# Two mixing products spread in parts over the last pair's norm and gate

## The chip, the cores and the metric

The kernel runs on one core of one Trainium2 chip. Its time is the device time of one launch in microseconds (us). Before the change three runs took 1109.98, 1111.24 and 1112.87 us; the median is 1111.24. Engine names are those of the profile: PE is TensorE (PEld its weight loads), DVE is VectorE, ACT is ScalarE, POOL is GpSimd, SP is SyncE, which here issues all DMAs.

## The reference, cut to what matters

Two blocks run one after the other on 512 tokens of width 1024, all in float32. The first (attention beside a convolution) ends long before the place of the change. The second is

```python
h = rms_norm_2(x, norm_mix_g)
mix, q_mem = rwkv7_time_mix(h, ...)              # 12 heads of 64: a gated delta rule over the tokens
mem_out = memory_cross_attention(q_mem, ...)     # 4 heads of 64 over 256 memory tokens
x = x + jnp.concatenate([mix, mem_out], axis=-1) @ w_out      # the mixing products
u = rms_norm_2(x, norm_ffn_g) @ w_ff1            # 1024 -> 4096
x = x + jnp.square(jax.nn.relu(u)) @ w_ff2       # 4096 -> 1024
```

and `rwkv7_time_mix` ends, for each head, with the scan, a norm and a gate:

```python
y = delta_rule_scan(r_h, heads(decay), k_h, v_h, -kk, kk * a_h)
y = (y - mean) * rsqrt(var + GN_EPS) * lnx_g + lnx_b         # over the 64 features of a head
return (y + bonus) * g, q_mem
```

## The kernel before, in words

**Tiles.** Activations lie feature-major: a tile is 128 features by 512 tokens. The 12 heads go as 6 pairs of heads, p = 0 to 5, one tile each; the two tiles of the memory attention are the seventh and eighth. All eight tiles are `CAT` ("mixed" in the profile). Each of the eight mixing products mix0 to mix7 makes one output tile out of all eight tiles of `CAT`.

**Large products in three matmuls.** The large weight products don't use full float32 matmuls. Each operand is split into a high half, rounded to fp32r, and a low half, the rest; a tile's product is high x high, high x low and low x high: three matmuls, L809 to L811 in `split_product`. For a weight block (128 x 1024) ScalarE makes the high half (`weights_high`, L1538) and VectorE the low one (`weights_low`, L1942). For a tile of `CAT` ScalarE makes `CATH` (`mixed_high`, L1832) and VectorE `CATL` (`mixed_low`, L2324). `CAT_ORDER` is the order of the tiles in a product: 0, 1, 2, 3, 4, 6, 7, 5; tile 5, of the last pair, comes last. Small products (`one`, L819) are full float32.

**The last pair.** For each pair TensorE builds the inverse of a triangular matrix in five levels (b = 2, 4, 8, 16, 32), solves with it, and then walks the chain: six steps of state, n = 1 to 6. Each is a small matmul (`next_state`, L1295) followed by VectorE's step (`scaled_sum`, L1886, 128 x 64), and by the state's product with the queries (`from_state`, L1286); the last of these is for chunk 7. Then VectorE adds the result into `CAT[p]` (L2451). The norm is: TensorE's mean (`gn_mean`), VectorE's centring (`gn_centre`), ScalarE's squares (`gn_squares`, L1781), TensorE's variance (`gn_square`), ScalarE's logarithm and exponential (`gn_rstd`, L1460 and L1462), VectorE's two steps (`gn_finish`); then TensorE's gate product (`gate_low_rank`) and VectorE's multiplication (`gate`, L2318). For pairs 0 to 4 all this lies in the levels of the next pair. For pair 5 nothing of the kind follows, and the three products stand alone behind the chain. Beside the levels and the chain of pair 5 lie eight units of memory attention (`memory_unit`: scores, row maxima, exponentials, division, turning, values).

**The order of work.** Each engine runs its own list, written out by hand, in order; semaphores tie the lists together. Before the change `mixed_high` for tiles 0 to 4 stands on ScalarE between the steps of the chain; the high half of mix0's weights comes after the chain; on VectorE the low halves of the first three tiles and of mix0's weights come behind `gn_centre`, those of the other five behind `gate`. TensorE runs mean, variance and gate of pair 5 one after the other, then mix0 to mix7 whole, with a wait for each tile in mix0 alone.

**Weights.** SyncE loads blocks of 512 KB in the order of `BLOCKS` into a ring of six buffers. While the pairs run, blocks alternate between buffers 0 and 1, and buffers 2 to 5 hold the split halves of the pairs' weights (`pair_weights_high`, `pair_weights_low`, two of each). The last blocks of that kind are the two query blocks qm0 and qm1. From mix0 on all six buffers take raw blocks, and the split halves go to another place (`weights_high`, `weights_low`, two of each), over what the pairs used. Ahead of mix0's load SyncE waits for qm1's product, then issues the reload of the saved residual (2 MB, L724).

**PSUM.** `psum_order` lists every product with its bank; before, mix0 to mix7 take the next bank in rotation.

Of the kernel before, what the change touches and what calls it, by code (L numbers as in the profile page):

```python
# [87 lines left out]
MU_STEPS = (1, 2, 3, 4)  # L88
ROTATE_7 = -1
# [71 lines left out]
VALUES_ROOM = RING + 5  # L161
EARLY_BLOCKS, EARLY_ROOMS = 2 * DK + len(EARLY), 9
# [3 lines left out]
SLOT += [n % 2 for n in range(len(PAIR_BLOCKS))]  # L166
# [46 lines left out]
def psum_order():  # L213
# [76 lines left out]
    for p in range(NP):  # L290
# [43 lines left out]
        if p + 2 < NP:  # L334
            aside(f"kks_{p + 2}")
        elif not final:
            aside("hs9")
    for n, x in enumerate(("gm", "gv", "gg")):
        o.append((f"{x}_{NP - 1}", 1, n % 2))
    rotation[0] = None  # L340
    add(*(f"mix{m}" for m in range(DK)))
# [46 lines left out]
def build(nc, small, tables, xT, ctxT, memT, weights, saved, outT):  # L388
    plan = psum_plan()
    with ExitStack() as ctx:  # L390
# [253 lines left out]
        def group(q):  # L644
            return sum(q >= SPLIT_AT[n] for n in ("out0", "wdad", "mix0"))
# [46 lines left out]
        def _(sp):  # L692
# [6 lines left out]
            for b, name in enumerate(BLOCKS):  # L699
# [19 lines left out]
                if b == BLOCK_AT["mix0"]:  # L719


                    sp.wait_ge(*is_full("qm1"))
                    sp.wait_ge(x_saved, 16 * DK)
                    sp.dma_start(X[:], saved).then_inc(x_in, 16)  # L724
                if BEFORE[b] is not None:

                    before = last_product(BLOCKS[BEFORE[b]])
                    if before in SPLIT_AT and BLOCKS[BEFORE[b]] not in ("k", "v"):

                        sp.wait_ge(w_low, SPLIT_AT[before] + 1)  # L730
                    elif before is None:
                        mod_seen += 1
                        sp.wait_ge(mod_block_used, mod_seen)
                    else:
                        sp.wait_ge(*is_full(before))
# [29 lines left out]
        def _(pe):  # L765
# [648 lines left out]
            for step in (gn_mean, gn_square, gate_low_rank):  # L1414
                step(NP - 1)

            def mixed_tile(n, k):
                pe.wait_ge(cat_low, n + 1)
# [4 lines left out]
            for m in range(DK):  # L1423
                full_inc(split_product(f"mix{m}", take(f"mix{m}"), lambda k: CATH[:, k, :], lambda k: CATL[:, k, :],
                                       order=CAT_ORDER, each=mixed_tile if m == 0 else None), f"mix{m}")
# [22 lines left out]
        def _(act):  # L1448
# [336 lines left out]

            pair_start(0)
# [7 lines left out]
            for p in range(NP):  # L1794
# [6 lines left out]
                for b in LEVELS:  # L1801
                    if b == LEVELS[3] and p + 1 < NP:
                        copy_out(f"mv_{p}", TAM[:, :, :, C:2 * C],
                                 src=bank(f"mv_{p}").rearrange("p (h c t) -> p c h t", c=G, h=HEADS))
                    if p and b == LEVELS[0]:
                        gn_squares(p - 1)
                    if p and b == LEVELS[1]:
                        gn_rstd(p - 1)
                    if p == NP - 1:
                        memory_unit(MU_AMID.get(LEVELS.index(b)))  # L1810
                        if b == LEVELS[2]:
                            copy_out(f"mv_{p}", TAM[:, :, :, C:2 * C],
                                     src=bank(f"mv_{p}").rearrange("p (h c t) -> p c h t", c=G, h=HEADS))
                        memory_unit(MU_BEHIND.get(LEVELS.index(b)))
                    if p + 1 < NP and b == LEVELS[1]:
                        pair_values(p + 1)
                if p + 2 < NP:
                    pair_start(p + 2)
                for h in range(HEADS):
# [11 lines left out]
            def mixed_high(k):  # L1831
                act.activation(CATH[:, k, :], CAT[:, k, :], ACT.Copy).then_inc(cat_high, 1)  # L1832


            act.wait_ge(*is_free(f"gr_{NP - 2}"))
            for n in range(len(CHAIN)):
                if n < len(MU_STEPS):
                    memory_unit(MU_CHAIN + n)
                if n < NP - 1:
                    act.wait_ge(*is_free(f"gg_{n}"))  # L1840
                    mixed_high(n)
            weights_high(SPLIT_AT["mix0"])
            gn_squares(NP - 1)
            gn_rstd(NP - 1)
            for j in range(2):
                act.wait_ge(*is_free(f"mo{j}"))
                mixed_high(NP + j)
            act.wait_ge(*is_free(f"gg_{NP - 1}"))
            mixed_high(CAT_ORDER[-1])
            for q in range(SPLIT_AT["mix0"], len(SPLIT)):  # L1850

# [16 lines left out]
                if q + 1 < len(SPLIT):  # L1868
# [4 lines left out]
        def _(vec):  # L1873
# [472 lines left out]
            for p in range(NP):  # L2346
# [69 lines left out]
                else:  # L2416
                    memory_unit(MU_SOLVE)
# [10 lines left out]
                for n in CHAIN:  # L2428
# [5 lines left out]
                    if p == NP - 2 and n == G:  # L2434
                        memory_queries(0)
                    if p + 2 < NP:
# [17 lines left out]
                elif p + 1 < NP:  # L2454
                    memory_queries(1)
            gn_centre(NP - 1)
            for n in range(3):
                mixed_low(n)
            weights_low(SPLIT_AT["mix0"])
            gn_finish(NP - 1)  # L2460
            gate(NP - 1)
            memory_heads(1)
            for n in range(3, DK - 1):
                mixed_low(n)
            mixed_low(DK - 1)

            vec.wait_ge(x_in, 16)
            for q in range(SPLIT_AT["mix0"], len(SPLIT) + 1):
# [28 lines left out]
                if q + 1 < len(SPLIT):  # L2497
# [164 lines left out]
```

## Time and profile before

| | |
|---|---|
| Profiled execution: its own time, its span | 1111.37 us, 1109.6 us |
| Mean granted TensorE clock over the span | 0.995 |
| PE busy | 1064.8 us, 96% |
| PEld busy | 830.4 us, 75% |
| DVE busy | 643.0 us, 58% |
| ACT busy | 442.0 us, 40% |
| Share of PE, DVE, ACT in the chain of work that ended last | 80%, 11%, 4% |
| DMA | 94.98 MB, 86 GB/s in the mean |

The busy shares are means over stages with different limits; the stretch that matters here is some 60 us long, from 655 to 715 us of the span. A granted clock of 1.00 is 2.4 GHz, 0.50 is 1.2 GHz. In the timeline, matmuls are pipelined and overlap: the pace of a row of matmuls is the distance of their starts, not their durations. A number in square brackets is the idle time of that engine before the instruction, and what ended it.

### The profile page before, as it was taken

What the parts mean: (1) busy time and instruction counts of PE and PEld (TensorE: products, weight loads), DVE (VectorE), ACT (ScalarE), POOL (GpSimd) and SP (SyncE); (2) the same over time, 40 slices, a digit from 0 to 9 for tenths busy, and PEclk for the clock granted to TensorE, in tenths of its full rate; (3) what the DMA queues carried; (4) which work ended last, traced back from release to release, by engine and by line L of the source; (5) the groups of instructions that cost most, each with busy time, mean ns of one, the idle gap of its engine ahead of it and who ended that gap; (6) DMA issues with size and microseconds to landing.
All of it is one profiled execution on the core that took longest, in us unless ns stands there. A gap on an engine that the chain in (4) does not pass through costs nothing.

```text
span 1109.6 us, 22545 instructions
## 1 busy us (share of the span) xinstructions
PE 1064.8 (96%) x9836; PEld 830.4 (75%) x9836; DVE 643.0 (58%) x996; ACT 442.0 (40%) x716; POOL 12.6 (1%) x14
## 2 busy tenths in 40 slices
PE   8999998898999999999999999899999999999998
PEld 6777775766787777767767767587888888888887
DVE  4569899846467675848576746655443323444322
ACT  5354554667425543333424134443333112334111
POOL 0000000000000000000000000000000000000000
PEclk9999999999999999999999999999999999999999
DMA  9812224000522210110110040122323223333330
GB/s 362 348 57 95 73 85 166 2 1 1 190 95 78 75 40 21 41 40 22 40 31 30 3 191 3 58 95 89 94 91 108 95 95 95 95 95 94 96 105 29
DMA packets 26161, 94.98 MB, mean 86 GB/s; under 512 B 2897, under 2 KB 3153, under 8 KB 25553
## 3 DMA queue, kind: packets, MB, share of 16 engines
q1 hardware_dynamic: 26064, 93.54, 24.8%
q8 instruction: 79, 1.29, 0.5%
q14 instruction: 18, 0.14, 0.0%
HBM read 89.34 MB, written 4.19 MB: 84 GB/s over the span
## 4 chain that ended last, share of the span: by engine, by line
PE 80%; DVE 11%; ACT 4%; issue 3%; DMA 1%; SPq 1%; POOL 0%; DVEq 0%; ACTq 0%
PE psum L809 20%; PE psum L811 19%; PE psum L810 19%; PE psum L819 4%; DVE work L1886 3%; PE psum L1203 3%; PE psum L993 2%; PE psum L950 2%; DMA ring<-weights 1%; PE psum L1216 1%; PE psum L1029 1%; PE psum L1275 1%; PE psum L1252 1%; PE psum L1171 1%; DVE small_temps L2073 1%
## 5 line engine op out<-in xcount | busy, mean ns | idle before, releaser
L1942 DVE TENSOR_TENSOR weights_low<-ring,weights_high 128x1024 fp32r<-128x1024 f32 x72 | 88.3, 1226 | 75.1 <-ACT weights_high L1538 75.1
L1538 ACT ACTIVATE weights_high<-ring 128x1024 fp32r<-128x1024 f32 x72 | 75.8, 1053 | 129.5 <-PE psum L811 127.6
L809 PE MATMUL psum<-normed_high,weights_high 128*128 128x512 f32 x256 | 101.5, 397 | 0.1
L811 PE MATMUL psum<-normed_high,weights_low 128*128 128x512 f32 x256 | 101.1, 395 | 0.0
L810 PE MATMUL psum<-normed_low,weights_high 128*128 128x512 f32 x256 | 101.1, 395 | 0.0
L810 PE MATMUL psum<-hidden_low,weights_high 128*128 128x512 f32 x256 | 99.6, 389 | 0.0
L811 PE MATMUL psum<-hidden_high,weights_low 128*128 128x512 f32 x256 | 99.6, 389 | 0.0
L809 PE MATMUL psum<-hidden_high,weights_high 128*128 128x512 f32 x256 | 99.6, 389 | 0.0
L1508 ACT ACTIVATE work<-psum 128x384 f32<-128x384 f32 (+1 forms) x116 | 57.0, 541 | 70.6 <-PE psum L950 25.6
L1886 DVE SCALAR_TENSOR_TENSOR work<-work,small_sb 128x512 f32<-128x512 f32 x116 | 80.0, 746 | 0.1
L809 PE MATMUL psum<-pair_normed_high,pair_weights_high 128*128 128x512 f32 x176 | 76.8, 436 | 0.8 <-DVE normed_low L1946 0.8
L810 PE MATMUL psum<-normed_low,pair_weights_high 128*128 128x512 f32 x176 | 69.0, 392 | 0.0
L811 PE MATMUL psum<-pair_normed_high,pair_weights_low 128*128 128x512 f32 x176 | 69.0, 392 | 0.0
L1865 ACT ACTIVATE work<-work 128x512 f32<-128x512 f32 x32 | 20.2, 633 | 105.3 <-DVE work L1883 105.3
L809 PE MATMUL psum<-normed_high,in_weights_high 128*128 128x512 f32 x144 | 59.8, 415 | 1.9 <-DVE in_weights_low L1942 1.9
L809 PEld LDWEIGHTS psum<-normed_high,weights_high 128*128 128x128 f32 x256 | 48.1, 188 | 12.1 <-issue 0.8
L810 PEld LDWEIGHTS psum<-normed_low,weights_high 128*128 128x128 f32 x256 | 48.1, 188 | 11.6 <-issue 0.2
L811 PE MATMUL psum<-normed_high,in_weights_low 128*128 128x512 f32 x144 | 56.8, 394 | 0.0
L810 PE MATMUL psum<-normed_low,in_weights_high 128*128 128x512 f32 x144 | 56.8, 394 | 0.0
L811 PEld LDWEIGHTS psum<-normed_high,weights_low 128*128 128x128 f32 x256 | 48.1, 188 | 11.5
L811 PEld LDWEIGHTS psum<-hidden_high,weights_low 128*128 128x128 f32 x256 | 48.1, 188 | 10.1
L810 PEld LDWEIGHTS psum<-hidden_low,weights_high 128*128 128x128 f32 x256 | 48.1, 188 | 10.0
(281 smaller groups left out, 2106.4 us busy)
## 6 DMA issues: line engine op xcount, KB each, us to landing
ring<-weights SPq DMA_DIRECT2D x135, 512.0 KB, 3.6
work<-weights SPq DMA_DIRECT2D x10, 512.0 KB, 13.1
residual<-xT SPq DMA_DIRECT2D x4, 512.0 KB, 6.1
mixed<-weights SPq DMA_DIRECT2D x4, 512.0 KB, 7.1
residual_saved<-residual SPq DMA_DIRECT2D x8, 256.0 KB, 4.5
residual<-residual_saved SPq DMA_DIRECT2D x1, 2048.0 KB, 9.0
outT<-residual SPq DMA_DIRECT2D x8, 256.0 KB, 3.2
tables_sb<-tables SPq DMA_DIRECT2D x1, 1280.0 KB, 13.4
```

Of the source, the lines that this page charges most:

```text
L809: pe.matmul(out, wh, high(k), start=first and n == 0, stop=False)
L810: pe.matmul(out, wh, low(k), start=False, stop=False)
L811: ins = pe.matmul(out, wl, high(k), start=False, stop=last and n == len(order) - 1)
L819: full_inc(pe.matmul(take(name, w), stationary, moving, start=True, stop=True), name)
L950: last = pe.transpose(out[:, t * P:(t + 1) * P], src[:, t * P:(t + 1) * P], tab("ident"))
L993: ins = pe.matmul(outs["beside"], weight, src, start=k == 0, stop=k == CK - 1)
L1203: ins = pe.matmul(out[rows(q), c, :], NT[rows(1 - q), h, c, :], XN[rows(1 - q), h, c, :], start=True, stop=True)
L1508: free_inc(act.activation(out, bank(name, w) if src is None else src, ACT.Copy), name)
L1538: act.activation(wsplit(q)[0], room_of(b), ACT.Copy).then_inc(w_high, 1)
L1865: act.activation(FS[:, t, :], FS[:, t, :], ACT.Square).then_inc(h_relu, 1)
L1886: return vec.scalar_tensor_tensor(out=out, in0=a, scalar=scalar, in1=b, op0=op, op1=ALU.add)
L1942: vec.tensor_tensor(low, room_of(b), high.bitcast(F32), ALU.subtract).then_inc(w_low, 1)
```

## The change

The first two mixing products are taken apart. Their weights are split as if they were two more query blocks: loaded into ring buffers 0 and 1, halves in the buffers of qm0 and qm1. The high halves are made on ScalarE in the level with b = 8 of the last pair, the low ones on VectorE ahead of the last pair's solve. The high halves of tiles 0 to 3 move to the same place on ScalarE, that of tile 4 to the end of the levels; the low halves of tiles 0 to 3 move into the chain on VectorE, behind the state steps 2 (tile 0), 3 (tiles 1 and 2) and 4 (tile 3). The other low halves, the copy of the second memory tile and the weights of mix2 and mix3 get new places around the norm. TensorE runs six matmuls of mix0, the mean, nine of mix0, the variance, six of mix0, the gate product, 21 of mix1, then the last tile of mix0 and of mix1. The blocks mix2 and mix3 also go through ring buffers 0 and 1, and mix4 to mix7 may be loaded only when mix1 is done, because their buffers hold the halves of mix0 and mix1. All mixing products wait tile by tile. Matmuls, splits and loads are the same in number.

```diff
+MIXED_AT = {2: [0], 3: [1, 2], 4: [3]}
+PAIR_MIX = 2
-SLOT += [n % 2 for n in range(len(PAIR_BLOCKS))]
+SLOT += [n % 2 for n in range(len(PAIR_BLOCKS) + PAIR_MIX + 2)]
...
+    o.append(("mix0", 1, 5))
     for n, x in enumerate(("gm", "gv", "gg")):
         o.append((f"{x}_{NP - 1}", 1, n % 2))
+    o.append(("mix1", 1, 4))
+    for n in range(DK - PAIR_MIX):
+        o.append((f"mix{PAIR_MIX + n}", 1, (0, 1, 2, 3, 6, 7)[n]))
     rotation[0] = None
-    add(*(f"mix{m}" for m in range(DK)))
...
-            return sum(q >= SPLIT_AT[n] for n in ("out0", "wdad", "mix0"))
+            return sum(q >= SPLIT_AT[n] for n in ("out0", "wdad", f"mix{PAIR_MIX}"))
...
@@ SyncE
-                if b == BLOCK_AT["mix0"]:
+                if name == f"mix{PAIR_MIX}":
                     sp.wait_ge(*is_full("qm1"))
                     sp.wait_ge(x_saved, 16 * DK)
                     sp.dma_start(X[:], saved).then_inc(x_in, 16)
+                if name == f"mix{PAIR_MIX + 2}":
+                    sp.wait_ge(*is_full(f"mix{PAIR_MIX - 1}"))
...
@@ TensorE
-            for step in (gn_mean, gn_square, gate_low_rank):
-                step(NP - 1)
             def mixed_tile(n, k):
-                pe.wait_ge(cat_low, n + 1)
+                pe.wait_ge(cat_low, CAT_ORDER.index(k) + 1)
+            def mixed_part(m, lo, hi):
+                out = bank(f"mix{m}") if lo else take(f"mix{m}")
+                ins = split_product(f"mix{m}", out, lambda k: CATH[:, k, :], lambda k: CATL[:, k, :],
+                                    order=CAT_ORDER[lo:hi], first=lo == 0, last=hi == DK, each=mixed_tile)
+                if hi == DK:
+                    full_inc(ins, f"mix{m}")
+            mixed_part(0, 0, 2)
+            gn_mean(NP - 1)
+            mixed_part(0, 2, 5)
+            gn_square(NP - 1)
+            mixed_part(0, 5, DK - 1)
+            gate_low_rank(NP - 1)
+            mixed_part(1, 0, DK - 1)
+            mixed_part(0, DK - 1, DK)
+            mixed_part(1, DK - 1, DK)
...
-            for m in range(DK):
-                full_inc(split_product(f"mix{m}", ...), f"mix{m}")
+            for m in range(PAIR_MIX, DK):
+                mixed_part(m, 0, DK)
...
@@ ScalarE, level b = 8 of the last pair
+                            for m in range(PAIR_MIX):
+                                weights_high(SPLIT_AT[f"mix{m}"])
+                            act.wait_ge(*is_free(f"gr_{NP - 2}"))
+                            for n in range(NP - 2):
+                                act.wait_ge(*is_free(f"gg_{n}"))
+                                mixed_high(n)
@@ ScalarE, behind the levels of the last pair
+                if p == NP - 1:
+                    act.wait_ge(*is_free(f"gg_{NP - 2}"))
+                    mixed_high(NP - 2)
@@ ScalarE, the chain of the last pair and behind it
-            for n in range(len(CHAIN)):
-                if n < len(MU_STEPS):
-                    memory_unit(MU_CHAIN + n)
-                if n < NP - 1:
-                    act.wait_ge(*is_free(f"gg_{n}"))
-                    mixed_high(n)
-            weights_high(SPLIT_AT["mix0"])
-            gn_squares(NP - 1)
-            gn_rstd(NP - 1)
+            for n in range(len(MU_STEPS)):
+                memory_unit(MU_CHAIN + n)
             for j in range(2):
                 act.wait_ge(*is_free(f"mo{j}"))
                 mixed_high(NP + j)
+            gn_squares(NP - 1)
+            weights_high(SPLIT_AT[f"mix{PAIR_MIX}"])
+            gn_rstd(NP - 1)
             act.wait_ge(*is_free(f"gg_{NP - 1}"))
             mixed_high(CAT_ORDER[-1])
+            weights_high(SPLIT_AT[f"mix{PAIR_MIX + 1}"])
...
-                if q + 1 < len(SPLIT):
+                if SPLIT_AT[f"mix{PAIR_MIX + 1}"] <= q < len(SPLIT) - 1:
                     weights_high(q + 1)
@@ VectorE, ahead of the last pair's solve
+                    for m in range(PAIR_MIX):
+                        weights_low(SPLIT_AT[f"mix{m}"])
                     memory_unit(MU_SOLVE)
@@ VectorE, behind a state step
+                    if p == NP - 1 and n in MIXED_AT:
+                        if n == min(MIXED_AT):
+                            vec.wait_ge(*is_full(f"yu_{p}"))
+                        for k in MIXED_AT[n]:
+                            mixed_low(k)
@@ VectorE, behind the chain
+            mixed_low(4)
+            memory_heads(1)
             gn_centre(NP - 1)
-            for n in range(3):
-                mixed_low(n)
-            weights_low(SPLIT_AT["mix0"])
+            mixed_low(5)
+            mixed_low(6)
+            weights_low(SPLIT_AT[f"mix{PAIR_MIX}"])
             gn_finish(NP - 1)
             gate(NP - 1)
-            memory_heads(1)
-            for n in range(3, DK - 1):
-                mixed_low(n)
             mixed_low(DK - 1)
+            weights_low(SPLIT_AT[f"mix{PAIR_MIX + 1}"])
...
-                if q + 1 < len(SPLIT):
+                if SPLIT_AT[f"mix{PAIR_MIX + 1}"] <= q < len(SPLIT) - 1:
                     weights_low(q + 1)
```

## Rows read from the trace of the kernel before

**Rows 1.** Windows: stretch, length, PE PEld DVE ACT POOL busy, clock, DMA share, GB/s

```profile
654.00:664.00 10.00, 8.65 (x148) 6.20 (x149) 7.82 (x17) 4.66 (x13) 0.00 (x0) 0.89 0.91 370
...
697.50:699.90 2.40, 1.47 (x28) 0.92 (x24) 0.85 (x3) 0.50 (x1) 0.00 (x0) 1.00 0.00 0
699.90:703.30 3.40, 1.12 (x2) 0.30 (x2) 2.08 (x4) 1.69 (x2) 0.00 (x0) 0.93 0.00 0
703.30:706.10 2.80, 2.78 (x4) 1.20 (x5) 2.24 (x3) 0.64 (x2) 0.00 (x0) 0.50 0.00 0
...
800.00:900.00 100.00, 100.00 (x438) 82.05 (x437) 38.53 (x41) 29.41 (x36) 0.00 (x0) 1.00 0.30 95
```

**Rows 2.** Timeline of PE behind the chain: start, duration, instruction, [idle before]

```profile
699.52 0.33 PE L1286 MATMUL psum<-work 64*64 64x64 f32 x4 [0.30 <-DVE work L1886]
700.75 1.12 PE L819 MATMUL psum<-mixed,tables_sb 128*128 128x512 f32 x2 [0.89 <-DVE mixed L2451]
703.32 2.07 PE L819 MATMUL psum<-head_squares,tables_sb 128*128 128x512 f32 x2 [1.45 <-ACT head_squares L1781]
...
711.04 0.39 PE L809 MATMUL psum<-mixed_high,weights_high 128*128 128x512 f32 x1
...
713.08 0.39 PE L809 MATMUL psum<-mixed_high,weights_high 128*128 128x512 f32 x1
...
719.40 0.39 PE L809 MATMUL psum<-mixed_high,weights_high 128*128 128x512 f32 x1
```

**Rows 3.** Timeline of PE where a small product stands between large ones

```profile
757.63 1.02 PE L819 MATMUL psum<-work,tables_sb 128*128 128x512 f32 x2
...
758.72 0.39 PE L810 MATMUL psum<-normed_low,weights_high 128*128 128x512 f32 x1
```

**Rows 4.** Timeline of DVE: state steps 3, 4 and 5, and low halves

```profile
696.73 0.28 DVE L1886 SCALAR_TENSOR_TENSOR work<-psum,small_temps,work 128x64 f32<-128x64 f32 x1 [1.26 <-PE psum L1295]
697.70 0.28 DVE L1886 SCALAR_TENSOR_TENSOR work<-psum,small_temps,work 128x64 f32<-128x64 f32 x1 [0.68 <-PE psum L1295]
698.44 0.28 DVE L1886 SCALAR_TENSOR_TENSOR work<-psum,small_temps,work 128x64 f32<-128x64 f32 x1 [0.46 <-PE psum L1295]
...
702.52 1.89 DVE L2324 TENSOR_TENSOR mixed_low<-mixed,mixed_high 128x512 fp32r<-128x512 f32 x3
...
709.50 3.09 DVE L2324 TENSOR_TENSOR mixed_low<-mixed,mixed_high 128x512 fp32r<-128x512 f32 x5
```

**Rows 5.** Timeline of DVE and ACT in the last pair's norm

```profile
701.91 0.69 DVE L1886 SCALAR_TENSOR_TENSOR mixed<-psum,mixed 128x512 f32<-128x512 f32 x1 [1.22 <-PE psum L819]
...
702.63 0.63 ACT L1781 ACTIVATE head_squares<-mixed 128x512 f32<-128x512 f32 x1 [1.65 <-DVE mixed L1886]
...
705.43 0.60 ACT L1460 ACTIVATE head_rstd<-psum 128x512 f32<-128x512 f32 x1 [2.16 <-PE psum L819]
...
706.72 0.75 DVE L1883 SCALAR_TENSOR_TENSOR mixed<-mixed,small_sb,head_rstd 128x512 f32<-128x512 f32 x1 [1.18 <-ACT head_rstd L1462]
...
708.29 0.69 DVE L2318 TENSOR_TENSOR mixed<-psum,mixed 128x512 f32<-128x512 f32 x1
```

**Rows 6.** The tile `ring` from 645 to 760 us: ns min/median/max, and landings

```profile
L1538 ACT ACTIVATE weights_high<-ring x10: 1043/1044/1057, 699.9 to 754.1; 128x1024 fp32r<-128x1024 f32 x10
L1942 DVE TENSOR_TENSOR weights_low<-ring,weights_high x10: 1219/1226/1228, 704.3 to 755.5; 128x1024 fp32r<-128x1024 f32 x10
...
DMA to landing us min/median/max: 3.4/4.0/13.3
```

**Rows 7.** Timeline of ACT and DVE in the levels, the solve and the chain

```profile
679.03 0.47 ACT L1623 ACTIVATE work<-psum,small_temps 128x256 f32<-128x256 f32 x1 [5.43 <-DVE small_temps L2073]
...
685.22 0.60 ACT L1508 ACTIVATE work<-psum 128x512 f32<-128x512 f32 x1 [1.49 <-PE psum L1252]
...
686.71 0.76 DVE L2073 TENSOR_REDUCE small_temps<-psum 128x1 f32<-128x256 f32 x2 [2.42 <-PE psum L819]
...
696.34 1.66 ACT L1832 ACTIVATE mixed_high<-mixed 128x512 fp32r<-128x512 f32 x3
```

More of the change, by code:

```diff
@@ L1413, in _ @@
                 from_state(p, NC - 1)
-            for step in (gn_mean, gn_square, gate_low_rank):
-                step(NP - 1)
             def mixed_tile(n, k):
-                pe.wait_ge(cat_low, n + 1)
+                pe.wait_ge(cat_low, CAT_ORDER.index(k) + 1)
[14 more added lines that the diff above has]
+            mixed_part(1, DK - 1, DK)
             def normed_tile(n, k):
                 pe.wait_ge(u_low, 2 * DK + n + 1)
-            for m in range(DK):
-                full_inc(split_product(f"mix{m}", take(f"mix{m}"), lambda k: CATH[:, k, :], lambda k: CATL[:, k, :],
-                                       order=CAT_ORDER, each=mixed_tile if m == 0 else None), f"mix{m}")
+            for m in range(PAIR_MIX, DK):
+                mixed_part(m, 0, DK)
             for h in range(HALVES):
@@ L1784, in gn_rstd, with mixed_high @@
                 rms(f"gv_{p}", HR[:, 1, :], S, 1.0 / DH, GN_EPS, gn_rs)
+            def mixed_high(k):
+                act.activation(CATH[:, k, :], CAT[:, k, :], ACT.Copy).then_inc(cat_high, 1)
             pair_start(0)
@@ L1829, in _ @@
                     head_norm("qm1")
-            def mixed_high(k):
-                act.activation(CATH[:, k, :], CAT[:, k, :], ACT.Copy).then_inc(cat_high, 1)
-            act.wait_ge(*is_free(f"gr_{NP - 2}"))
-            for n in range(len(CHAIN)):
-                if n < len(MU_STEPS):
-                    memory_unit(MU_CHAIN + n)
-                if n < NP - 1:
-                    act.wait_ge(*is_free(f"gg_{n}"))
-                    mixed_high(n)
-            weights_high(SPLIT_AT["mix0"])
-            gn_squares(NP - 1)
-            gn_rstd(NP - 1)
+            for n in range(len(MU_STEPS)):
+                memory_unit(MU_CHAIN + n)
             for j in range(2):
```

## The prediction

> **What bounds the kernel now.** I read the windows view first, stage by stage. From the first block of the feed-forward part to the end TensorE has no idle time: the stretch from 800 to 900 us is busy for 100.00 of 100 us, at full clock [rows 1]. So what is saved before that point comes off the end, and what is lost there is added. The hole is just ahead of the mixing products: in 697.50:699.90 TensorE is busy for 1.47 of 2.40 us, in 699.90:703.30 for 1.12 of 3.40, and in 703.30:706.10 it runs at a granted clock of 0.50, the 1.2 GHz level [rows 1]. Next I read TensorE's timeline there. The chain's last products end at 699.52 + 0.33 = 699.85, the mean of the last pair's norm starts at 700.75, its variance at 703.32, and the first matmul of mix2 at 719.40 [rows 2]. From 699.85 to 719.40 are 19.55 us, and in them TensorE does two mixing products and three small ones (mean, variance, gate).
>
> **What that work needs.** A mixing product is 8 tiles of 3 matmuls. Nine of them take 713.08 - 711.04 = 2.04 us, 0.227 each, and that is inside mix0, which already waits tile by tile, so the waits that the change adds to mix2 to mix7 cost nothing where the tile is there [rows 2]. 48 x 0.227 = 10.88. The price of a small product between such matmuls is seen in the feed-forward part: it starts at 757.63, and the second large matmul behind it at 758.72; 1.09 less 0.23 for the first is 0.86 [rows 3]. 3 x 0.86 = 2.58. Together 13.46. The stretch takes 19.55, so 6.09 us are waits and half clock. TensorE's work is the same after the change; it stands in the order 6 matmuls, mean, 9, variance, 6, gate, 21, 6. If nothing waits, all 6.09 come back.
>
> **What the chain pays.** Four low halves of tiles (`mixed_low`) now stand on VectorE between the last pair's state steps. Three of them in a row take 1.89 us and five 3.09, so a further one costs 0.60 and a single one lasts 0.69: neighbours overlap by 0.09 [rows 4]. The one after state step 2 has a free gap of 1.26 before step 3 [rows 4] and costs nothing. After step 3 (696.73, 0.28 long) two stand: the next operation can start at 696.73 + 0.19 + 2 x 0.60 = 698.12, and step 4 was at 697.70: 0.42 late. From there TensorE waits on every step (period 698.44 - 697.70 = 0.74 [rows 4]). After step 4 one stands: 0.19 + 0.60 = 0.79 against the period of 0.74: 0.05 more. I take 0.47; the bounds are 0, if TensorE had set step 4 anyway, and 4 x 0.60 = 2.40, if no gap covered any. Behind the delayed steps are queued VectorE's addition of the last state's product and the whole norm, so all of it moves.
>
> The Trainium skill, page "VectorE: DVE Perf Modes", section "The DRAIN you can't avoid", has a rule against this: the next operation does not start until the pipeline of the one before is empty. By it the operations would not overlap, step 4 would start at 698.39, step 5 another 0.23 late, 0.92 in all, and the time would be 0.45 us longer. The overlap of 0.09 in the row says otherwise for this form.
>
> **Which waits could end last in the new order.** The chain now ends at 699.85 + 0.47 = 700.32. The first 6 matmuls run to 701.68. The mean needs VectorE's addition, which released it 0.90 after the chain's end before [rows 2], at 701.22: no wait. It starts at 701.68; VectorE's centring began 1.16 after the mean's start (701.91 - 700.75), ScalarE's squares 0.72 after that, the variance 0.69 after that [rows 2, 5]: 704.25. TensorE comes to it at 701.68 + 0.86 + 2.04 = 704.58: no wait, by 0.33. The variance's result reaches ScalarE 1.16 later, at 705.74 (it was 2.11 before, 703.32 to 705.43, at half clock [rows 2, 5]); VectorE's finish follows 1.29 later (705.43 to 706.72), the gate 1.57 after that [rows 5]: 708.60, and the gate's product is out by then (6 matmuls to 706.80, product to 707.66). High and low half of the last tile follow with a hop of about 0.7 each, so TensorE may use it near 710.7. It wants it after 21 more matmuls, at 712.43. Slack 1.7; even with the norm's own old length from mean to gate, 708.29 - 700.75 = 7.54 [rows 2, 5], the tile would be there at 711.7. What VectorE does between fits: tile 4's low half and the copy of the second memory tile after the addition (to 702.5, centring at 702.84), two low halves, then mix2's low weights, 1.23 [rows 6], from 705.3 to 706.5, before the finish at 707.03. If that cover went, the finish slips by up to 1.2, inside the slack of 1.7. mix3's split ends near 712.3 and is wanted at 719.3.
>
> **What moves forward.** On ScalarE the high halves of mix0 and mix1, 2 x 1.04 [rows 6], and of four tiles, 4 x 0.55 (1.66 for three), together 4.3 us, go into the level with b = 8, where ScalarE then sat idle for 5.43 before 679.03; the fifth tile's 0.55 goes into an idle 1.49 before 685.22 [rows 7]. Cost nothing; without cover up to 4.3. On VectorE the two low weight halves (2 x 1.23 less one overlap of 0.09, 2.37) go before the row maxima at 686.71, where it sat idle for 2.42 [rows 7]. It fits with 0.05 to spare; without cover 2.4. On SyncE the residual's reload stays behind qm1. mix0 and mix1 are loaded earlier, into the ring's first two buffers, and mix2 and mix3 when VectorE has split those (near 686). New is the wait ahead of mix4: SyncE holds mix4 to mix7 and everything behind them until mix1's last matmul, near 713.8. mix4 must be split by mix3's end, 713.8 + 2 x 5.44 = 724.7; ScalarE 1.04 and VectorE 1.23 [rows 6] with hops need 2.4, so it must land by 722.3, 8.5 us after its issue. Landings between 645 and 760 us are 4.0 us in the median, 3.4 at least and 13.3 at most [rows 6], the longest in a burst of six blocks behind the 2 MB residual. I take 4.0, the row nearest to a burst without that transfer: no cost. At 13.3 the stall would be 4.8.
>
> **The sum.** 6.09 - 0.47 = 5.6, less 0.1, my estimate for the starts of eight parts instead of two products: 5.5. The profiled execution itself took 1111.37 (span 1109.6 and 1.8 around it), 0.1 over the median of 1111.24, so both give the same: 1111.4 - 5.5 = 1105.9.
>
> **The rivals.**
> *The clock falls under the dense part.* Before, it fell after the thin stretch and stayed at 0.50 for about 3.3 us (0.93 over 3.4 us, then 0.50 over 2.8 [rows 1]), doubling the variance product (2.07 against 1.12 [rows 2]). The chain's end stays as thin as it was, and in 654.00:664.00 TensorE was busy 8.65 of 10 us and the mean clock was still 0.89 [rows 1], so a fall needs no large hole. If it comes after 700.3 it hits dense matmuls: 3.3 us at half speed lose 1.65. Gain 3.85, time 1107.5. Against it: the holes of 0.89 and 1.45 us in that place [rows 2] are filled. The Trainium skill, page "TensorE: Matmul & The Clock Gate", section "What's actually happening", says that the throttled state is the default and activity releases it; by that rule alone the fuller order keeps 2.4 GHz and this rival is void, while the row 654.00:664.00 shows a fall under work.
> *mix4 comes late.* If its landing takes what the longest did, 13.3, TensorE stalls 4.8 us before mix4: gain 0.7, time 1110.7. It begins to cost at 8.5. For it speaks that six loads are released within one wait; against it that nothing as large as the residual stands before them.
> *Slower: the work moved forward isn't covered.* ScalarE's 4.3 us end at about 677.9, 1.1 before the exponentials of memory unit 4; VectorE's 2.37 have 0.05. If one of ScalarE's new waits (the loaded buffers, gates 0 to 3) were met late, by over 1.1, the block slides into the exponentials, then into the last level and, with VectorE's block behind it, into the solve. Uncovered in full it is 4.3 + 2.4, and the chain's bound 2.4: 9.1 against 6.1 gained, 1114.4. It decides from 3.6 us beyond the cover on. Against it: those waits are for events of earlier pairs.
>
> **Numbers.** Forecast 0.70 (1105.9, itself 1104.8 to 1107.0), clock 0.15 (1107.5), mix4 late 0.10 (1106 to 1110.7), slower 0.05 (up to 1114.4). 0.3% is 3.3 us, about what a measurement of this kernel tells from no change, so faster means under 1107.9. Faster: 0.69 + 0.08 + 0.02 = 0.79; slower 0.04; the rest, 0.17, the same. Low end: all 6.09 back and 0.7 of scatter (three runs lie within 2.9), 1104.6; high end 1109, with the worst half of the late landing and the slower case left out.
>
> **What would show it.** From the chain's last product to mix2's first matmul 14 us instead of 19.55, without a wait of TensorE over 0.3 and with the granted clock at 1.00; state step 4 about 0.4 later behind step 3 and the others at the old period; no idle time before mix4; VectorE's row maxima of unit 6 still within 2.5 us of the last level. I am wrong if the clock shows 0.50 in the mixing products, if TensorE waits for the split of mix2 or mix4, or if the feed-forward part, counted from its first matmul, is longer.

## The result and the profile after

The changed kernel takes 1104.6 us (median of 4, 1103.33 to 1105.43), the kernel before, run beside it, 1110.61 (median of 4, 1109.83 to 1112.87): ratio 0.9942, interval 0.9925 to 0.9959. The four runs of before are the three known ones and a fourth of 1109.83. The changed kernel is faster by 6.0 us (4.6 to 8.3 by the interval), where 5.5 were forecast; the time itself was forecast at 1105.9.

The profiled execution of after took 1104.59 us (span 1102.8, mean clock 0.998), 6.8 us less than that of before. From the page of after, the first line of the busy times and the shares of the chain that ended last:

```profile
PE 1061.6 (96%) x9836; PEld 829.5 (75%) x9836; DVE 642.7 (58%) x996; ACT 442.1 (40%) x716; POOL 12.6 (1%) x14
...
PE 81%; DVE 10%; ACT 4%; issue 3%; DMA 1%; SPq 1%; POOL 0%; DVEq 0%; ACTq 0%
```

TensorE has the same 96% and a point more of the chain; nothing in these two lines tells where 6.8 us went. The windows view does. These are the stretches of after that answer to [rows 1], with the same columns:

```profile
654.00:664.00 10.00, 8.65 (x156) 6.17 (x156) 8.14 (x18) 4.84 (x13) 0.00 (x0) 1.00 0.15 63
...
698.90:703.00 4.10, 4.10 (x16) 3.03 (x17) 3.53 (x6) 1.54 (x3) 0.00 (x0) 1.00 0.00 0
703.00:708.00 5.00, 5.00 (x20) 3.42 (x19) 3.67 (x5) 2.00 (x4) 0.00 (x0) 1.00 0.00 0
708.00:712.60 4.60, 4.60 (x21) 3.74 (x20) 2.32 (x3) 1.49 (x2) 0.00 (x0) 1.00 0.01 4
```

From the chain's end on TensorE is busy without a gap, at full clock. The first row shows something else: 654 to 664 us has the same 8.65 us of work as before, and the clock there is 1.00 where it was 0.89. TensorE's instructions there are not touched by the change; the DMA share differs, 0.15 instead of 0.91, since loads were moved. The timeline of TensorE in after, answering to [rows 2]:

```profile
698.54 0.33 PE L1294 MATMUL psum<-work 64*64 64x64 f32 x4 [0.30 <-DVE work L1915]
698.80 0.50 PE L817 MATMUL psum<-mixed_high,pair_weights_high 128*128 128x512 f32 x1
...
700.30 1.02 PE L827 MATMUL psum<-mixed,tables_sb 128*128 128x512 f32 x2
700.76 0.79 PE L817 MATMUL psum<-mixed_high,pair_weights_high 128*128 128x512 f32 x1
701.39 0.39 PE L818 MATMUL psum<-mixed_low,pair_weights_high 128*128 128x512 f32 x1
...
703.25 1.02 PE L827 MATMUL psum<-head_squares,tables_sb 128*128 128x512 f32 x2
...
712.62 0.39 PE L817 MATMUL psum<-mixed_high,weights_high 128*128 128x512 f32 x1
```

Chain end (698.54 + 0.33 = 698.87) to mix2 (712.62): 13.75 us, against 19.55. The holes of 0.89 and 1.45 us [rows 2] are gone, no row from 698.80 to 712.62 has an idle time in brackets, and the variance product takes 1.02 instead of 2.07. The small product's price (from 700.30 to the second large matmul behind it at 701.39 less 0.23) is 0.86, as read from [rows 3]. A third hole of before, inside mix0, is gone too. There TensorE waited for the low half of tile 3:

```profile
710.24 0.50 PE L809 MATMUL psum<-mixed_high,weights_high 128*128 128x512 f32 x1 [1.41 <-DVE mixed_low L2324]
```

On VectorE in after, the state steps (answering to [rows 4]) and the norm ([rows 5]):

```profile
695.26 0.28 DVE L1915 SCALAR_TENSOR_TENSOR work<-psum,small_temps,work 128x64 f32<-128x64 f32 x1 [0.67 <-PE psum L1303]
695.47 1.28 DVE L2353 TENSOR_TENSOR mixed_low<-mixed,mixed_high 128x512 fp32r<-128x512 f32 x2
696.67 0.28 DVE L1915 SCALAR_TENSOR_TENSOR work<-psum,small_temps,work 128x64 f32<-128x64 f32 x1
696.86 0.68 DVE L2353 TENSOR_TENSOR mixed_low<-mixed,mixed_high 128x512 fp32r<-128x512 f32 x1
697.46 0.28 DVE L1915 SCALAR_TENSOR_TENSOR work<-psum,small_temps,work 128x64 f32<-128x64 f32 x1
698.20 0.28 DVE L1915 SCALAR_TENSOR_TENSOR work<-psum,small_temps,work 128x64 f32<-128x64 f32 x1 [0.46 <-PE psum L1303]
...
701.36 0.69 DVE L1915 SCALAR_TENSOR_TENSOR mixed<-psum,mixed 128x512 f32<-128x512 f32 x1 [0.46 <-PE psum L827]
...
705.60 0.75 DVE L1912 SCALAR_TENSOR_TENSOR mixed<-mixed,small_sb,head_rstd 128x512 f32<-128x512 f32 x1 [0.68 <-ACT head_rstd L1485]
...
708.57 0.69 DVE L2353 TENSOR_TENSOR mixed_low<-mixed,mixed_high 128x512 fp32r<-128x512 f32 x1 [0.70 <-ACT mixed_high L1810]
```

Steps 3 to 6 start at 695.26, 696.67, 697.46 and 698.20: 1.41, 0.79, 0.74, so 2.94 us. Before they took 0.97 and twice 0.74 [rows 4], 2.46 unrounded. The chain pays 0.48. The last tile's low half ends at 709.26, ahead of its first reader.

The work moved forward found its cover. ScalarE in after, in the level with b = 8, where it sat idle for 5.43 us before [rows 7]:

```profile
672.02 2.00 ACT L1561 ACTIVATE pair_weights_high<-ring 128x1024 fp32r<-128x1024 f32 x2
673.91 2.18 ACT L1810 ACTIVATE mixed_high<-mixed 128x512 fp32r<-128x512 f32 x4
677.56 0.47 ACT L1646 ACTIVATE work<-psum,small_temps 128x256 f32<-128x256 f32 x1 [1.47 <-DVE small_temps L2102]
```

1.47 us of the gap are left. VectorE's second low weight half ends at 685.09 and its row maximum follows at 685.24, still waiting 0.15 for TensorE. The weights view of `ring` says "3.3/3.6/7.7" for minimum, median and maximum landing ([rows 6] had 3.4/4.0/13.3); mix4 starts without a wait. Behind mix2 nothing changed: from its first matmul to TensorE's last are 386.63 us in both traces (719.40 to 1106.03, 712.62 to 1099.25).

So the pair of profiles adds up: 5.80 from the stretch, less 0.48 in the chain, and 1.46 us more from between 658 and 667, where before's clock fell and after's did not: 6.78 of 1111.37 - 1104.59 = 6.78. That last term was the first thing to test.

### The profile page after: what moved, and what is told of

Read it like the earlier page. It is cut to its first block, busy times and chain, and to the rows that moved or that the text cites. A ratio compares the mean times of both kernels' runs of the same rounds, so it can differ in the third digit from the quotient of the medians.

```text
span 1102.8 us, 22559 instructions
## 1 busy us (share of the span) xinstructions
PE 1061.6 (96%) x9836; PEld 829.5 (75%) x9836; DVE 642.7 (58%) x996; ACT 442.1 (40%) x716; POOL 12.6 (1%) x14
## 4 chain that ended last, share of the span: by engine, by line
PE 81%; DVE 10%; ACT 4%; issue 3%; DMA 1%; SPq 1%; POOL 0%; DVEq 0%; ACTq 0%
PE psum L817 20%; PE psum L818 19%; PE psum L819 19%; PE psum L827 4%; DVE work L1915 3%; PE psum L1211 3%; PE psum L1001 2%; PE psum L958 2%; DMA ring<-weights 1%; PE psum L1224 1%; PE psum L1037 1%; PE psum L1283 1%; PE psum L1260 1%; PE psum L1179 1%; DVE small_temps L2102 1%
## 5 line engine op out<-in xcount | busy, mean ns | idle before, releaser
L1971 DVE TENSOR_TENSOR weights_low<-ring,weights_high 128x1024 fp32r<-128x1024 f32 x70 | 85.8, 1225 | 75.4 <-ACT weights_high L1561 75.4
L817 PEld LDWEIGHTS psum<-hidden_high,weights_high 128*128 128x128 f32 x256 | 48.1, 188 | 10.0
```

What stands on the lines that cost most here:

```text
L817: pe.matmul(out, wh, high(k), start=first and n == 0, stop=False)
L1971: vec.tensor_tensor(low, room_of(b), high.bitcast(F32), ALU.subtract).then_inc(w_low, 1)
```

## Experiments

Where kernels ran beside the same runs of before, those had a median of 1110.46 us (25 runs, 1108.72 to 1114.06) for the first group, 1110.33 (15 runs) for the second and 1111.56 (17 runs) for the third. The groups ran on three different chips. "The stretch" below is always the one from the end of the chain's last product to mix2's first matmul.

**Both kernels again: is the 1.46 us the change's?**

> The kernel before, unchanged, run again. Two theories of the 1.5 us that the changed kernel's profile gained between 658 and 665 us, where nothing but loads was moved: there the kernel before showed a granted clock of 0.50 for 3.3 us and the changed one 1.00. Theory A, chance: TensorE's activity is the same and thin in that place, and whether the clock falls differs from one execution to the next; then some executions of the kernel before show a mean clock of 0.997 instead of 0.995 and are 1.5 us shorter, and this profile may show 1.00 in 661:665. Theory B, the kernel's own: the burst of 5 MB of loads that ran there (or another thing fixed by the program) makes it fall; then every execution shows 0.50 there, and a mean clock of 0.995. Time 1110.6 by both.

> The changed kernel, unchanged, run again: 1104.6. Theory A: some executions show one more fall of the clock (mean clock 0.997 instead of 0.998) and are 1.5 us longer. Theory B: none does in that place, all stay at 0.998.

Measured: before 1111.17 us (ratio 1.0005, 0.9996 to 1.0015), after 1104.71 (1103.94 to 1104.92; ratio 0.9945, 0.9928 to 0.9962). Two executions of after at a mean clock of 0.997 took 1104.92 and 1104.86 us, two at 0.998 took 1104.57 and 1103.94: a difference in the sense of theory A, but smaller than its 1.5. Windows of before_again, then of after_again:

```profile
660.00:680.00 20.00, 18.61 (x444) 13.39 (x444) 13.73 (x39) 8.04 (x26) 0.00 (x0) 0.92 0.16 65
700.00:720.00 20.00, 17.10 (x55) 10.88 (x56) 13.75 (x19) 7.49 (x11) 0.00 (x0) 0.83 0.18 56
```

```profile
655.00:659.00 4.00, 2.65 (x32) 1.42 (x28) 3.11 (x7) 1.17 (x3) 0.00 (x0) 1.00 0.00 0
659.00:663.00 4.00, 4.00 (x80) 2.90 (x81) 1.77 (x6) 1.13 (x4) 0.00 (x0) 0.57 0.02 4
```

After has the fall at 659 us too, in another execution, and it costs the same there: from 658.80 to 667.61 us TensorE takes 8.81 us for what takes 7.30 in after (659.99 to 667.29). With DMA share 0.02 the fall doesn't need the loads. So the 1.46 us can't be booked to the change. Whether the fall is as frequent in both kernels isn't shown: where nothing fills the idle stretch ahead of it, it is in 2 of 3 traces with the loads of before and in 2 of 7 with those of after. The second row of before_again matters more: 0.83 over 20 us is 6.8 us at 1.2 GHz, twice what the profiled execution of before showed there. Its stretch from the chain's end to mix2 took 20.20 us instead of 19.55.

**The order alone: TensorE's order undone, all splits left early.**

```diff
...
-            mixed_part(0, 0, 2)
             gn_mean(NP - 1)
-            mixed_part(0, 2, 5)
             gn_square(NP - 1)
-            mixed_part(0, 5, DK - 1)
             gate_low_rank(NP - 1)
+            mixed_part(0, 0, DK - 1)
             mixed_part(1, 0, DK - 1)
```

> The changed kernel with TensorE's order undone alone: mean, variance and gate product one after the other, then 7 tiles of mix0, 7 of mix1, the last tile of both. Early splits, low halves in the chain and loads stay. My theory (the holes around the norm's products were the cost): from the chain's last product, mean at +0.90, variance at +3.47, gate product done at +5.2 at full clock, 42 matmuls 9.5, six more 1.4: mix2 starts at +16.1 instead of +13.75, 1106.9; if the clock falls in the holes again, variance and gate last twice as long, +1.7: 1108.6. Rival (it was the late split and the late tiles behind the norm that cost, and the spread adds nothing): within 0.5 of 1104.6.

Measured: 1110.28 us (ratio 1.0, 0.9988 to 1.0012). In this order the early splits bring nothing that the time shows. TensorE's timeline and windows:

```profile
701.13 1.15 PE L827 MATMUL psum<-mixed,tables_sb 128*128 128x512 f32 x2 [0.89 <-DVE mixed L2485]
703.73 2.07 PE L827 MATMUL psum<-head_squares,tables_sb 128*128 128x512 f32 x2 [1.45 <-ACT head_squares L1802]
...
719.21 0.39 PE L817 MATMUL psum<-mixed_high,weights_high 128*128 128x512 f32 x1
```

```profile
702.00:709.00 7.00, 5.55 (x10) 2.85 (x10) 5.19 (x8) 3.43 (x5) 0.00 (x0) 0.51 0.00 0
```

The two holes are back, with the lengths of [rows 2], and over them nearly 7 us at 1.2 GHz, the last third now under dense mixing products. The stretch takes 18.97 us. What the early splits saved the clock took again; the next two runs show how much that was. I had expected 1108.6 with a fall of the old length.

**The clock's share of it: dummy matmuls in the holes.** Two 128x512 f32 matmuls, whose result nobody reads, one ahead of the mean and one ahead of the variance; once in the kernel before, once in order_behind. The lines are those of order_filler, without the wait that frees their bank; before_filler uses another bank.

```diff
...
+            def filler():
+                pe.matmul(psum[:, 6 * S:7 * S], tab("heads"), CAT[:, 0, :], start=True, stop=True)
+            filler()
             gn_mean(NP - 1)
+            filler()
             gn_square(NP - 1)
```

> The kernel before with two full float32 matmuls of 128x512, whose results nobody reads, put on TensorE: one between the chain and the mean, one between the mean and the variance. They fill the holes without doing useful work. If the clock falls because of those holes, it now stays at 1.00, the variance product lasts 1.1 instead of 2.07 and everything behind it comes 1.0 earlier: 1109.6. Rival: the clock falls all the same (the chain itself is thin enough): 1110.6 to 1110.9.

> The changed kernel with TensorE's order undone (mean, variance, gate product in a row, mix0 and mix1 behind them), and with two full float32 matmuls of 128x512 whose results nobody reads, one ahead of the mean and one between mean and variance. Undoing the order alone gave 1110.28, with 18.97 us from the chain's last product to mix2 and the clock at 0.50 for 6 us of them. If the clock is what lies between that and my 16.1, the two fillers keep it at 1.00 and the stretch is near 16.2: about 1107.0. If the holes as such cost it (the norm's chain ends last anyway), it stays at 18 to 19: 1110.

Measured: before_filler 1109.6 us (ratio 0.9994, 0.998 to 1.0009), the number expected, though the interval holds 1; in its trace the clock stays at 1.00 in the stretch, which still takes 18.62 us (698.07 to 716.69). The waits that are left are one for the squares and two for low halves (of weights, then of a tile):

```profile
697.74 0.33 PE L1286 MATMUL psum<-work 64*64 64x64 f32 x4 [0.30 <-DVE work L1893]
...
701.53 1.13 PE L819 MATMUL psum<-head_squares,tables_sb 128*128 128x512 f32 x2 [0.58 <-ACT head_squares L1788]
...
704.01 0.47 PE L809 MATMUL psum<-mixed_high,weights_high 128*128 128x512 f32 x1 [0.50 <-DVE weights_low L1949]
...
707.50 0.50 PE L809 MATMUL psum<-mixed_high,weights_high 128*128 128x512 f32 x1 [1.20 <-DVE mixed_low L2331]
...
716.69 0.39 PE L809 MATMUL psum<-mixed_high,weights_high 128*128 128x512 f32 x1
```

order_filler 1106.81 (ratio 0.9973, 0.9963 to 0.9983). Its windows where order_behind had 0.51, then the ends of its stretch:

```profile
698.00:702.00 4.00, 3.41 (x11) 1.38 (x12) 3.53 (x6) 1.54 (x3) 0.00 (x0) 1.00 0.00 0
702.00:709.00 7.00, 7.00 (x28) 5.00 (x28) 5.23 (x7) 3.48 (x5) 0.00 (x0) 1.00 0.01 2
```

```profile
697.98 0.33 PE L1294 MATMUL psum<-work 64*64 64x64 f32 x4 [0.30 <-DVE work L1920]
...
714.78 0.40 PE L817 MATMUL psum<-mixed_high,weights_high 128*128 128x512 f32 x1
```

Work that computes nothing makes the kernel 3.5 us faster (1110.28 to 1106.81; the intervals of the ratios don't overlap). Not all of that lies in the stretch: it goes from 18.97 to 16.47 us, 2.50 shorter. From there to the 13.75 of after are 2.72 more, the overlap of real work with the norm. So between order_behind and after the clock and the overlap are about equal.

For the change itself the traces, one execution each, give another split. At full clock the stretch is 18.62 us with the order and the splits of before, 16.47 with the early splits and 13.75 with the spread. Of the 5.80 us between before and after the clock is then 0.93 (19.55 less 18.62), the early splits 2.15 and the spread 2.72. The early splits do count, once the clock holds; their price is the 0.48 us in the chain.

**The load of mix4: SyncE's wait one product later.**

```diff
-                    sp.wait_ge(*is_full(f"mix{PAIR_MIX - 1}"))
+                    sp.wait_ge(*is_full(f"mix{PAIR_MIX}"))
```

> The changed kernel with SyncE's wait ahead of mix4 put 5.44 us later, to the end of mix2 instead of mix1. My price for that wait was zero, with mix4 wanted 8.5 us after its issue. Issue near 718.3 then, and mix4's split is wanted at 723.5. If the six blocks that are released together land one after the other, mix4 is there 3.3 us later, at 721.6, its split takes 2.4 more: a stall of 0.5, 1105.2. If they land together, 7.7 us later (the longest landing of the changed kernel there): a stall of 4.9, 1109.5.

Measured: 1105.31 us (ratio 0.9956, 0.9943 to 0.9968). The first block lands long before the last (3.4 us at least and 7.4 at most for the loads between 700 and 740 us), as in the first theory. ScalarE and TensorE in its trace:

```profile
721.51 1.06 ACT L1561 ACTIVATE weights_high<-ring 128x1024 fp32r<-128x1024 f32 x1 [1.51 <-DMA ring<-weights]
```

```profile
724.09 0.47 PE L817 MATMUL psum<-mixed_high,weights_high 128*128 128x512 f32 x1 [0.66 <-DVE weights_low L1971]
```

Issued at 718.02, the first of the burst is there at 721.51, 3.5 us later, and TensorE waits 0.66 us for it. In after the same load goes out 5.2 us earlier (712.8), so its reserve is 4.5 us.

**The chain's 0.48: low halves moved behind it, and mixing tiles put into it.** low_behind splits tiles 2 to 4 on VectorE only after the last state product; fill_chain keeps them in the chain and gives TensorE a tile of mix0 in each of the last state steps. Of both edits only the tables are shown here.

```diff
-MIXED_AT = {2: [0], 3: [1, 2], 4: [3]}
+MIXED_AT = {2: [0], 3: [1]}
...
```

```diff
-MIXED_AT = {2: [0], 3: [1, 2], 4: [3]}
+MIXED_AT = {2: [0], 3: [1], 4: [2], 5: [3], 6: [4]}
+MIX_BESIDE = {5: (0, 1), 6: (1, 2), 7: (2, 3)}
...
```

> The changed kernel with the low halves of tiles 2 and 3 moved out of the chain to behind the addition of the last state's product, and the copy of the second memory tile (with ScalarE's high half of it) moved behind the centring. My theory: state step 4 is no longer held (step 3 to step 6 takes 2.46 again instead of 2.94) and nothing else ends later: 0.48 less, 1104.1. Rival: the norm now starts later by the two low halves, TensorE waits for the variance, and the gain is given back: 1104.6 or a little more.

> The changed kernel with the spread begun earlier: one tile of mix0 (three matmuls) on TensorE ahead of state steps 5, 6 and ahead of the last state's product, one low half of a tile on VectorE behind each of the state steps 2 to 6, three tiles of mix1 between mean and variance, and one tile of mix2 ahead of the last tiles of mix0 and mix1. Nine matmuls (2.04) leave the part behind the chain; each of the three steps waits 0.30 for the one before, so three matmuls of 0.68 lengthen it by 0.29 with the change of kind, 0.87 in all, against the 0.48 that the low halves cost now: 1.6 less, 1103.0. Rival: the small state products wait for the large ones in TensorE's queue by the whole 0.7 a step, 2.1 in all: 1104.2 to 1104.6.

Measured: low_behind 1104.35 us (1102.96 to 1108.35; ratio 0.9951, 0.9933 to 0.997), fill_chain 1104.2 (1102.69 to 1105.61; ratio 0.9946, 0.9933 to 0.9959). No time here is told apart from after's; the traces are. low_behind's steps start at 694.11, 695.08, 695.83 and 696.57, the 2.46 us of before, and its stretch is 13.74 long: without the low halves of tiles 2 and 3 the 0.48 is gone from the chain. fill_chain's TensorE:

```profile
695.28 0.51 PE L820 MATMUL psum<-mixed_high,pair_weights_high 128*128 128x512 f32 x1
695.63 0.39 PE L821 MATMUL psum<-mixed_low,pair_weights_high 128*128 128x512 f32 x1
695.86 0.40 PE L822 MATMUL psum<-mixed_high,pair_weights_low 128*128 128x512 f32 x1
696.19 0.33 PE L1306 MATMUL psum<-work 64*64 64x64 f32 x4
696.35 0.28 PE L1297 MATMUL psum<-work 64*64 64x64 f32 x4
696.57 0.50 PE L820 MATMUL psum<-mixed_high,pair_weights_high 128*128 128x512 f32 x1
```

```profile
690.00:709.00 19.00, 19.00 (x145) 13.35 (x144) 13.04 (x28) 7.46 (x15) 0.00 (x0) 1.00 0.00 1
```

TensorE has no idle time left from 690 to 709 us, and still little came of it: from state step 3 to TensorE's last matmul are 403.01 us (694.35 to 1097.36) against 403.99 in after (695.26 to 1099.25), 0.98 less where 1.6 were expected. A state step with a tile beside it takes 1.28 us (695.31 to 696.59 on VectorE) instead of 0.74. The tile's three matmuls are worth 0.69 at the pace of 0.23; each change between the two kinds of matmul takes about 0.1 more (0.33 or 0.35 from start to start instead of 0.23). A step grows by 0.54, where I had put 0.29 and the rival 0.7. So a tile gains 0.69 - 0.54 = 0.15, less than the wait of 0.30 us that it fills, from which I had reckoned.

**The fall at 660 us: one dummy matmul between the heads of the first memory unit.**

```diff
                         one(f"e{i}_{h}", QM[rows(h), j, qt * P:(qt + 1) * P], KMEM[rows(h), j, :], SM)
+                        if (i, h) == (0, 0):
+                            pe.wait_ge(*is_free(f"gm_{NP - 2}"))
+                            pe.matmul(bank(f"gm_{NP - 2}"), tab("heads"), CAT[:, NP - 2, :], start=True, stop=True)
```

> The kernel before with one added matmul (128x512, f32, read by nobody) in the memory unit beside the last pair's first inverse level, between its two heads, where TensorE of the kernel after idles 1.35 us (658.64 to 659.99 us). Theory: the clock fall at 660 to 665 us, which some executions have and others not, answers to this idle stretch; in the profiled pair it cost 1.47 us, in another execution 0.3. Filled, it is gone from every execution: median 1109.5 us (1110.4 less about 0.9), the fall at 701 to 708 us stays. Rival: the clock falls there whatever this one stretch holds, or falls later instead: 1110.4 us, and the trace still shows a granted clock under 1 between 659 and 666 us.

> The kernel after with the same added matmul. Theory: 1104.0 us (1104.65 less the 0.3 to 1.5 us of the fall in about half of the executions), granted clock 0.998 in all. Rival: 1104.7 us, with some executions at 0.997 or lower as before.

> fill_chain with the same added matmul. fill_chain's six executions fell into 1102.7 to 1103.1 us at clock 0.998 and 1105.3 to 1105.6 us at 0.995 to 0.997. Theory: with the idle stretch at 659 us filled only the first group is left: 1102.9 us. Rival: the second group's fall lies elsewhere: 1104.2 us again, in two groups.

Measured: before_early 1109.79 us (ratio 0.9986, 0.9974 to 0.9999), after_early 1105.34 (1103.12 to 1106.93; ratio 0.9949, 0.9931 to 0.9967), early_chain 1103.59 (1102.81 to 1104.34; ratio 0.9934, 0.9916 to 0.9951). In none of the three traces does the clock fall between 655 and 666 us, but it falls elsewhere. It doesn't fall there in six traces without the added matmul either (after, order_behind, before_filler, order_filler, low_behind, fill_chain), so these runs don't show that the matmul is what kept it. One window of before_early, two of after_early, one of early_chain:

```profile
697.00:704.00 7.00, 4.15 (x16) 1.79 (x17) 3.84 (x8) 1.69 (x2) 0.00 (x0) 0.65 0.00 0
```

```profile
694.00:698.00 4.00, 2.63 (x44) 1.88 (x40) 2.87 (x8) 0.37 (x1) 0.00 (x0) 1.00 0.00 0
698.00:702.00 4.00, 4.00 (x10) 2.48 (x9) 1.92 (x4) 0.63 (x1) 0.00 (x0) 0.57 0.00 0
```

```profile
20.00:40.00 20.00, 18.12 (x186) 13.85 (x185) 9.98 (x17) 6.00 (x10) 0.00 (x0) 0.91 1.03 419
```

after_early shows in the open what the first rival described: behind the thin end of the chain (2.63 of 4 us busy) the clock falls under the dense part. TensorE's timeline there:

```profile
698.25 0.63 PE L819 MATMUL psum<-mixed_high,pair_weights_low 128*128 128x512 f32 x1
...
699.95 1.87 PE L827 MATMUL psum<-mixed,tables_sb 128*128 128x512 f32 x2
700.87 1.18 PE L817 MATMUL psum<-mixed_high,pair_weights_high 128*128 128x512 f32 x1
```

From its chain's end, 697.74, to mix2 at 713.13 are 15.39 us: 1.64 more than the 13.75 of after. For after the expectation of 1104.0 fell; no time is gained, as the rival said (1104.7). early_chain still falls into two groups, three executions at 1102.81 to 1103.04 us and three at 1104.13 to 1104.34, as its rival said. before_early came near its 1109.5, with its interval just outside 1; with falls that come and go I don't take that for a price of this one place. early_chain has the lowest median, but its interval overlaps those of after, low_behind and fill_chain.

## Why the prediction was right and where it was wrong

*The mechanism and its terms.* 6.09 us to get back less 0.1 for the starts of parts: 5.80 came, so the term of 0.1 was 0.29 (13.75 against 13.46). The 6.09 hold a wait that the prediction doesn't name, the 1.41 us for the low half of tile 3. Chain 0.47: 0.48. Mean and variance without a wait on TensorE: so, with centring at 701.36 and the variance at 703.25. ScalarE's and VectorE's cover: held, 1.47 us and 0.15 us left. mix4 at no cost: held, and hold_mix4 puts the reserve at 4.5 us. From mix2 to the end unchanged: 386.63 us both times. So the pair of profiles gives 5.32 us for the change itself (5.80 less 0.48), a little under the forecast of 5.5. The forecast's share, 5.5 of 1111.4 us (ratio 0.9951), lies inside both measured intervals.

The rule of the Trainium skill, page "VectorE: DVE Perf Modes", section "The DRAIN you can't avoid", would have made the chain 0.92 longer as the prediction took it; two low halves in a row take 1.28 us here, one 0.68, so they overlap, and the chain paid 0.48. The same section adds that a next operation which is not held starts earlier; the trace agrees with that addition, which the prediction left out.

*What failed is the sum's last line, "so both give the same: 1111.4 - 5.5 = 1105.9",* in two of its terms.

First the base, 1111.4. 1111.24 was the median of three runs; with one run more it is 1110.61, in two further groups it is 1110.46 and 1110.33. Of the 1.3 us between 1105.9 and 1104.6 that is 0.8 (1111.4 less 1110.61), and the change had nothing to do with it. A third group gave 1111.56: the base moves by a microsecond from group to group. The other 0.5 is the gain, 6.0 instead of 5.5.

Then the clock's part, within "6.09 us are waits and half clock", which was read from one execution, with a fall of about 3.3 us. That was the mildest of three: the stretch took 19.55 us there, 20.20 in before_again (6.8 us at half clock) and 20.51 in before_early, which would give 6.74 and 7.05 us in place of 6.09. With the 0.65 us of before_again the forecast of the gain would have been 6.2; 6.0 and 5.8 (1110.46 - 1104.71) were measured. That this is where the 0.5 comes from is argued, not shown: it lies inside the interval of the gain, and a fall at 660 us that is rarer in after would have the same effect. That the pair of profiles shows 6.78 us, and not the 5.32 of the change itself, is the luck of two executions.

The low end had the same fault. "All 6.09 back and 0.7 of scatter" left no room for a base that is 0.8 lower; the median came to lie on the end itself, and single runs below it.

*The rivals.* The clock under the dense part: the mechanism exists and its price, 1.65, was right (1.64 in after_early), but it came in one of the seven traces of the spread order. In after, after_again, hold_mix4 and low_behind the stretch took 13.74 to 13.76 us. The rival's argument from 654.00:664.00, that a fall needs no large hole, was misread: an idle 1.35 us of TensorE ends at 659.93 there, about as long as the longer hole of the norm. The Trainium skill, page "TensorE: Matmul & The Clock Gate", section "What's actually happening", has activity release the throttled state. Those four traces agree with it; in after_early the clock fell with TensorE at work, behind a stretch busy for 2.63 of 4 us, so work under way was not enough there to keep it. Late mix4 and uncovered work: neither came.

*What stays open.* Which executions get a fall, and at which of the four places where one was seen (20 to 40, 180 to 200, 659 to 665, 698 to 709 us), none of these runs decides. Filling the idle stretch ahead of one of them left the others. Nor is it shown how much of the 6.0 us comes from falls outside the stretch.

## What to carry to other kernels

Dense work put into a dependent stretch can pay twice: it fills the holes, and it keeps the clock that the holes would have cost. Here the waits were the larger part: 4.87 us (18.62 to 13.75), against 0.93 for the clock in the profiled execution of before and 1.58 and 1.89 in two others (20.20 and 20.51 less 18.62). A dummy matmul in each hole tells the two apart, if the stretch is read in the trace; the times alone mix it with falls elsewhere. Before a gain is read off a window at half clock, look at that window in a second execution, and subtract the gain, as a share, from a base of more than three runs.

## What the runs showed of the hardware

The clock fell to the 1.2 GHz level where TensorE had short holes only: around holes of 0.89 and 1.45 us, for 3.3 us in one execution and 6.8 in another of the same kernel; behind the chain with 2.63 of 4 us busy, in one of seven traces; in the loading stage (20 to 40 us) of early_chain, with 18.12 of 20 us busy, behind a wait of 1.88 us for a load, while fill_chain kept a clock of 1.00 there behind a wait of 1.97.

A change between the float32 state products of 64x64 and the split products of 128x512 costs TensorE about 0.1 us each way (0.33 and 0.35 us from start to start instead of 0.23). A tile of three matmuls put into a wait of 0.30 us gained 0.15.
